# Last layer's up projection: products of 512 tokens issued as two of 256

## What was changed

In `up3` alone, every product of 512 tokens is issued as two of 256. For one block the order becomes: the three products for tokens 0 to 255, then the three for tokens 256 to 511, into the two halves of the same bank. The flag that opens the accumulation stands on the first product of the tile only.

```diff
-        def products(pe, name, rhs, taken, ready=None, bank_free=None, after_first=None, after_unit=None, bank_of=None):
+        def products(pe, name, rhs, taken, ready=None, bank_free=None, after_first=None, after_unit=None, bank_of=None, halves=False):
...
-                        nc.tensor.matmul(psum[:, m, :], high_r[:, r % HIGHS, blk], x_high,
-                                         start=(k0 + k == 0), stop=False)
-                        nc.tensor.matmul(psum[:, m, :], high_r[:, r % HIGHS, blk], x_low,
-                                         start=False, stop=False)
-                        mm = nc.tensor.matmul(psum[:, m, :], ring_low[:, r % R, blk], x_high,
-                                              start=False, stop=end)
+                        for t in ((slice(0, T),) if not halves else (slice(0, T // 2), slice(T // 2, T))):
+                            nc.tensor.matmul(psum[:, m, t], high_r[:, r % HIGHS, blk], x_high[:, t],
+                                             start=(k0 + k == 0 and t.start == 0), stop=False, skip_group_check=halves)
+                            nc.tensor.matmul(psum[:, m, t], high_r[:, r % HIGHS, blk], x_low[:, t],
+                                             start=False, stop=False, skip_group_check=halves)
+                            mm = nc.tensor.matmul(psum[:, m, t], ring_low[:, r % R, blk], x_high[:, t],
+                                                  start=False, stop=end, skip_group_check=halves)
...
                     products(pe, up, two_parts(XH, XL), scaled, handed.ready(pe),
-                             lambda m: wait(pe, out_taken, last_in_bank(out_name, m)), total)
+                             lambda m: wait(pe, out_taken, last_in_bank(out_name, m)), total, halves=last)
```

## The program it belongs to

```python
def swiglu_ffn(x, norm_g, w13, w2):
    g, u = jnp.split(rms_norm_2(x, norm_g) @ w13, 2, axis=-1)
    return (jax.nn.silu(g) * u) @ w2
```

## Where the time went without the edit

| | |
|---|---|
| timed runs (three) | 2790.01 to 2792.25 us, median 2791.01 us |
| profiled execution, first to last instruction | 2788.5 us |
| median of the timed runs less that span | 2.5 us |
| TensorE products busy | 2714.7 us, 97% of the span, 13902 instructions |
| TensorE weight loads busy | 2149.0 us, 77% |
| VectorE, ScalarE, GpSimd busy | 55%, 38%, 28% |
| data moved | 218.98 MB |

### One profiled run, no edit

How to read it: one execution, slowest core, us unless ns; L and a number is a source line. 1 busy time by engine, 2 the same in 40 slices (tenths; PEclk the granted TensorE clock), 3 DMA queues, 4 the chain that set the end, 5 groups by cost and what they waited for, 6 DMA issues and landing times. The chain is left out here.

```text
span 2788.5 us, 37901 instructions
## 1 busy us (share of the span) xinstructions
PE 2714.7 (97%) x13902; PEld 2149.0 (77%) x13902; DVE 1521.6 (55%) x1931; ACT 1050.5 (38%) x1869; POOL 787.1 (28%) x715
## 2 busy tenths in 40 slices
PE   8999999899999999999999999999999999999999
PEld 6888888656798788888777765788888756888887
DVE  4477763464756676764567665544434266644422
ACT  5433332434345433333345545322222358322221
POOL 3231111350834431112102655311112054311100
PEclk9999999999999999999999999999999999999999
DMA  4222223311100022233222121323233200222233
GB/s 154 76 97 93 96 91 95 111 53 53 61 2 20 31 98 93 95 92 96 92 78 76 37 61 33 98 91 98 98 89 100 91 31 1 76 98 98 96 89 102
DMA packets 80541, 218.98 MB, mean 79 GB/s; under 512 B 21917, under 2 KB 22045, under 8 KB 80158
## 3 DMA queue, kind: packets, MB, share of 16 engines
q1 hardware_dynamic: 79262, 215.17, 24.5%
q10 hardware_dynamic: 1152, 2.10, 0.2%
HBM read 215.14 MB, written 2.10 MB: 78 GB/s over the span
## 5 line engine op out<-in xcount | busy, mean ns | idle before, releaser
L312 PE MATMUL psum<-rounded,high_r 128*128 128x512 f32 x3040 | 1200.5, 395 | 30.4 <-DVE rounded L400 10.3
L316 PE MATMUL psum<-rounded,ring_low 128*128 128x512 f32 x3040 | 1187.1, 391 | 0.0
L314 PE MATMUL psum<-rounded,high_r 128*128 128x512 f32 x3040 | 1187.0, 390 | 0.0
L337 ACT ACTIVATE high_r<-ring 128x1024 fp32r<-128x1024 f32 (+2 forms) x432 | 420.4, 973 | 1378.6 <-PE psum L316 1354.2
L342 DVE TENSOR_TENSOR ring_low<-ring,high_r 128x1024 fp32r<-128x1024 f32 (+2 forms) x432 | 524.9, 1215 | 539.2 <-ACT high_r L337 537.8
L312 PEld LDWEIGHTS psum<-rounded,high_r 128*128 128x128 f32 x3040 | 572.9, 188 | 183.4 <-issue 35.4
L316 PEld LDWEIGHTS psum<-rounded,ring_low 128*128 128x128 f32 x3040 | 572.8, 188 | 120.9
L314 PEld LDWEIGHTS psum<-rounded,high_r 128*128 128x128 f32 x3040 | 573.4, 189 | 118.0 <-issue 1.7
L786 DVE TENSOR_TENSOR arena<-psum,inverse 128x512 f32<-128x512 f32 x176 | 121.5, 691 | 314.5 <-PE psum L316 314.3
L639 POOL CAST rounded<-rows 128x512 f32 (+1 forms) x88 | 53.8, 611 | 785.8 <-DVE rows L791 785.8
L435 POOL TENSOR_TENSOR arena<-resid 128x512 f32<-128x512 f32 x41 | 52.3, 1276 | 237.9 <-DVE resid L423 237.9
(11 more groups left out here) (419 smaller groups left out, 2859.6 us busy)
## 6 DMA issues: line engine op xcount, KB each, us to landing
ring<-in_up SPq DMA_DIRECT2D x176, 512.0 KB, 3.4
ring<-in_down SPq DMA_DIRECT2D x64, 384.0 KB, 3.1
ring<-in_down SPq DMA_DIRECT2D x64, 320.0 KB, 2.9
ring<-in_even_in SPq DMA_DIRECT2D x36, 512.0 KB, 3.3
ring<-in_sgu_in SPq DMA_DIRECT2D x16, 512.0 KB, 3.6
ring<-in_even_out SPq DMA_DIRECT2D x16, 384.0 KB, 3.1
ring<-in_qkv SPq DMA_DIRECT2D x12, 512.0 KB, 3.3
ring<-in_sgu_out SPq DMA_DIRECT2D x8, 512.0 KB, 3.4
```

Of the source, the lines that this page charges most:

```text
L312: nc.tensor.matmul(psum[:, m, :], high_r[:, r % HIGHS, blk], x_high, start=(k0 + k == 0), stop=False)
L314: nc.tensor.matmul(psum[:, m, :], high_r[:, r % HIGHS, blk], x_low, start=False, stop=False)
L316: mm = nc.tensor.matmul(psum[:, m, :], ring_low[:, r % R, blk], x_high, start=False, stop=end)
L337: nc.scalar.activation(high_r[:, r % HIGHS, 0:nk * P], ring[:, r % R, 0:nk * P], ACT.Copy).then_inc(unit_high, 1)
```

## Timing with the edit

Change in run time: +0.42%.

| | before | after |
|---|---|---|
| median of the timed runs, us | 2790.19 (2787.82 to 2792.25, 6 runs) | 2801.72 (2799.84 to 2804.03, 6 runs) |
| span of the profiled execution, us | 2788.5 | 2798.2 |
| start of `up3`, us in the span | 2421.36 | 2417.21 |
| `up3`, its first product to the first of `down3`, us | 240.49 | 254.28 |
| `down3`, its first product to its last, us | 119.45 | 119.48 |

The ratio is 1.0042, interval 1.003 to 1.0054, or 8.4 to 15.1 us. The kernel became slower by 0.4%, about what was forecast (2805.1 us, range 2787 to 2825).

A forecast was written before the change was run, and what follows sets the result against it. TensorE's pace alone was taken to set up3's length, 226.6 ns per product. 1056 x 13.3 ns = +14.1 us on the 2788.5 us span gave 2802.6, plus 2.5 us to the timed median: 2805.1 us, range 2787 to 2825.

The forecast's parts named there:

- (a): Weight loads in up3: twice as many cost nothing, hidden by the halves, with 111.4 ns as floor of a half.
- (b): Products in up3: 13.3 ns beyond column time, paid per product, makes a half 120.0 ns, +14.1 us; chance 0.55.
- hand-over between products: Reading of the 13.3 ns beyond column time in up3 as passing from product to product, doubled by halving.
- the 2.3 ns of the float32 passes: Time left per float32 instruction beyond its columns, cited as support for a small sum paid per instruction.
- swings: Starts behind up3's float32 product lie 0.22 to 0.24 us apart, cited for a cost per product rather than per column.
- upper bound of 129.4 ns: Highest price of a half in up3, if each pays 22.7 ns beyond its columns: +34 us.
- (c): Sum for the kernel: 1056 x 13.3 ns = +14.1 us, span 2802.6 us, timed median 2805.1 us.
- Supply rate: Rival in up3: column supply limits, a half takes 113.3 ns (114.5 if mixed), 2790 to 2796 us; chance 0.32.
- loads lead: Rival in up3: halves wait for their weights, pace 111.4 ns, 4.0 us less, 2787 us; chance 0.05.
- dearer halves: Rival in up3: load and product delay each other without steady rhythm, up to +34 us, 2825 us; chance 0.08.
- Repeated weights: Fourth way in up3, excluded by the counts: the first two products' repeated weights would be loaded only once.
- The named signs: Changed profile: up3 some 254 us, halves listed near 283 ns, clock 1.00, down3 unchanged, ACT and DVE waits up about 14 us.

The follow-up runs named there:

- quarters: The changed kernel with four float32r products of 128 tokens in place of two of 256: 3020.0 us, ratio 1.0825 to the kernel before.
- alternate: The changed kernel with its halves reordered so that neighbouring products write to different halves of the bank: 2804.03 us, ratio 1.0059 to the kernel before.
- all four: The change made in the up projections of all four layers in place of the last alone: 2844.85 us, ratio 1.0201 to the kernel before.
- bfloat16: The kernel before with bfloat16 parts for float32r: up3 whole products 2777.84 us, up3 halves 2779.16 us, all four up projections with whole products 2743.58 us.
- uneven parts: The changed kernel with parts of 384 and 128 tokens in place of 256 and 256: 2853.32 us, ratio 1.0235 to the kernel before.

## Review

### Why the prediction was right

**(a) Loads hidden: right, with 8.4 ns to spare.** A half takes 120.0 ns, its load at least 111.6 (quarters). The listed load grew from 188 to 192 ns, and loads are under way all the time, but the even 120 ns show that none is waited for.

**(b) The surplus once per product: right to the nanosecond.** 120.0 ns per half was forecast, and 120 is what nearly every distance shows. The reason given for it was only an inference from the unsteady starts of the earlier trace rows, and it was weaker than it read. What the runs showed: the surplus is not one of accumulation (alternate), not of the surroundings (all four), and mostly not of products as such (bfloat16, 2.4 ns). It is a cost of each float32r product, the same at 256 and 512 columns, with 2 to 3 ns unexplained at 384. That it is a hand-over between products is not shown. The prediction's other support, the 2.3 ns of the float32 passes, spoke for a small sum per instruction and not for 13.3 ns. So the size was forecast exactly, but the choice of 120.0 ns over 113.3, held at 0.55, was in part luck.

Behind the float32 product, where the earlier trace rows swung between 0.22 and 0.24 us, the halves of the kernel after come at 0.11 to 0.12:

```profile
2423.95 0.28 PE L315 MATMUL psum<-rounded,high_r 128*128 128x256 f32 x1
...
2424.06 0.28 PE L317 MATMUL psum<-rounded,ring_low 128*128 128x256 f32 x1
...
2424.18 0.28 PE L313 MATMUL psum<-rounded,high_r 128*128 128x256 f32 x1
...
2424.30 0.28 PE L315 MATMUL psum<-rounded,high_r 128*128 128x256 f32 x1
```

So the swings, the main reason for choosing 120.0, don't carry over to halves, and the upper bound of 129.4 ns, built on them, was too high.

**(c) The sum: right to 0.3 us in its own stage.** `up3` grew by 13.79 us, 14.1 were forecast. The 0.3 us lie at its start: 240.49 less 1056 x 226.6 leaves 1.2 us for the float32 product and what lies around it, 254.28 less 2112 x 120.0 leaves 0.8. Two things of before are not there after: the swings of the earlier trace rows, and a wait of 0.3 us of TensorE's loads for DVE's last rounded inputs (line 400) at the end of the first unit, which comes 24 x 13.3 ns = 0.3 us later with the change. The prediction had left these gaps as they were. The median grew by 11.5 us (8.4 to 15.1); the forecast time of 2805.1 us is 3.4 us above the median after. It started from a median of 2791.01 us (3 runs), the comparison from 2790.19, which is 0.8 of it; the other 2.6 us are the forecast growth of 14.1 less 11.5, and 14.1 lies within the interval of the timed runs.

**The rivals.** Supply rate (113 to 114.5 ns) and loads lead (111.4 ns) are excluded by the distances of 120 ns, dearer halves by their steadiness. It is the pace that decides, for the times given to the rivals were not worked out from their paces: by the prediction's own prices 117 to 126 ns per half make 2799 to 2818 us, not 2802 to 2812, and the measured 2801.72 us fell between the two stretches of time that it named, 2790 to 2796 and 2802 to 2812. Repeated weights are not skipped either: 2043 loads for 2043 products, also in the alternate order, where they follow each other directly. The named signs came true: `up3` at 254 us, listed 283 ns rather than 276 or 274, clock 1.00, `down3` unchanged, waits of ACT and DVE up by 13.5 and 13.7 us.

**What stays open.** Whether the 13.3 ns belong to the 4-byte columns that stream, to the 4-byte weights, or to both: the bfloat16 kernels changed both at once, and one operand alone was not tried. Nor does any run tell a cost of the product from one of its load, since every product here has a load of its own. Two rows of before narrow it. The float32 passes of the earlier trace rows have 4-byte columns and a load of 4-byte weights each, and are left with 2.3 ns:

```profile
97.04 3.44 PEld L889 LDWEIGHTS psum<-arena 128*128 128x128 f32 x16
```

So 4-byte operands alone do not bring the surplus. These passes take two cycles for a column and the products at the lower clock have no surplus: it was seen only where 4-byte columns come at one per cycle of 2.4 GHz. The other row speaks against the length of the load as the cause. Products whose weights have only 32 columns, with a load listed at 108 ns, still take (2.72 - 0.16) / 11 = 233 ns each, 0.16 being what the listed duration has over the pace:

```profile
1363.94 2.72 PE L2290 MATMUL psum<-rounded,rounded 128*32 128x512 f32 x11 [1.08 <-DVE rounded L2744]
```

### What to carry to other kernels

Read a product's price from start to start and split it into columns and surplus before cutting it up: a surplus that is paid per product comes once more with each cut, and here 13.3 ns a thousand times is 14 us. Where TensorE sets the pace, issue float32r products as wide as the bank allows, and expect no time per product, on average, below that of one weight load (111.6 ns here). Where coarser parts are acceptable, bfloat16 parts save the surplus, 11 ns per product of 512 columns, without any change of order.

### What was not expected of the hardware

- A float32r product carries 13.3 ns at 2.4 GHz, with 256 columns as with 512, a bfloat16 one 2.4 ns, although a column adds the same to both: (226.6 - 120.0) / 256 and (215.7 - 109.1) / 256 are 0.416 ns, one cycle of 2.4 GHz. At the lower clock the float32r products have no surplus at all.
- The rhythm is exact: `up3` after, `up3` in the alternate order and all four stages of the kernel with halves everywhere take the same 254.28 us.
- A load of 128 bfloat16 columns is listed with 98 ns, one of 4-byte columns with 188 to 192, and the latter are 111.3 to 111.6 ns apart on average where they set the pace (quarters).
- Where loads set the pace, the distance between two listed starts is not the price of one product: in the uneven parts the first 128 of a block is followed after 60 ns, less than its columns and surplus, and the first 384 after 230.
